# The delta rule's block inverse in quarter products, behind two projections of head 1, with its masks made early

### What is the reference?

```python
def chunk_gated_delta_rule(q, k, v, g, beta):
    ...
    kb, vb = k * bt, v * bt
    ...
    L = jnp.where(strict, jnp.einsum('bhnid,bhnjd->bhnij', kb, k) * decay, 0.0)
    T = lax.linalg.triangular_solve(L + eye, jnp.broadcast_to(eye, L.shape), left_side=True,
                                    lower=True, unit_diagonal=True)
    u = T @ vb
    w = T @ (kb * jnp.exp(gc)[..., None])
    A = jnp.einsum('bhnid,bhnjd->bhnij', q, k) * decay
    ...
    def step(state, inp):
        qd_i, kd_i, u_i, w_i, a_i, gl_i = inp
        v_new = u_i - jnp.einsum('bhcd,bhde->bhce', w_i, state)
        o = jnp.einsum('bhcd,bhde->bhce', qd_i, state) + jnp.einsum('bhcj,bhje->bhce', a_i, v_new)
        state = state * gl_i[..., None, None] + jnp.einsum('bhcd,bhce->bhde', kd_i, v_new)
        return state, o

def token_mixer(x, w_in, conv_w, a_log, dt_bias, norm_w, w_branch_a, w_branch_b, w_out):
    proj = x @ w_in
    (q_a, k_a, v_a, q_b, k_b, v_b, z_b, a_b, b_b, gate_a, gate_b) = jnp.split(
        proj, np.cumsum(IN_SIZES)[:-1].tolist(), axis=-1)
    y_a = moba_attention(heads_a(q_a), heads_a(k_a), heads_a(v_a)).reshape(Bsz, S, MOBA_WIDTH)
    y_b = gated_delta_net(q_b, k_b, v_b, z_b, a_b, b_b, conv_w, a_log, dt_bias, norm_w)
    merged = jax.nn.sigmoid(gate_a) * (y_a @ w_branch_a) + jax.nn.sigmoid(gate_b) * (y_b @ w_branch_b)
    return merged @ w_out
```

### What does the change do?

The inverse keeps the 64 by 64 quarters apart: up to 64 wide, all operands hold only the two quarters on the diagonal (`LM`, `W`, `TI`, `UH`), each multiplied on its own half of the partitions; the last level computes only the quarter off the diagonal. The masks of two levels are made ahead of time, together. The 16 by 16 blocks are brought in by SyncE alone, u16 first. The query and key projections of head 1 stand before the inverse; its value projection, its scores and its gate stand behind the scan, around the mean squares. In the scan, waits are by group, and `S1` times `qd1` stands before the product with `R`. At the start x is loaded ahead of the a and b columns, whose split is made later, and one of nine opening products is dropped. A ScalarE helper `query_key` holds what its `attend` had inline. Declarations of buffers and the copies of head 1 that follow from the order are left out below.

```diff
@@ sync @@
         sp.dma_start(const[:, 0:P], table[:, 0:P]).then_inc(ident_in, 16)
-        sp.dma_start(w_ab[:], w_in_v[:, :, COL["ab"]:COL["ab"] + 16]).then_inc(wab_in, 16)
         for n in range(2):
             sp.dma_start(x_nat[:, :, n * 512:(n + 1) * 512], x_v[:, :, n * 512:(n + 1) * 512]).then_inc(x_in[n], 16)
+        sp.dma_start(w_ab[:], w_in_v[:, :, COL["ab"]:COL["ab"] + 16]).then_inc(wab_in, 16)
...
-            if n == ATT_TILES + 7:
-
-                sp.wait_ge(t16_set, 1)
-                sp.dma_start(t16.rearrange("r m i j -> (r m) i j"), tblk[:]).then_inc(t16_out, 16)
+            if n == ATT_TILES + 9:
+
                 sp.wait_ge(t16_set, 2)
                 sp.dma_start(u16.rearrange("r m i j -> (r m) i j"), ublk[:]).then_inc(u16_out, 16)
-                sp.wait_ge(clear16, 2)
-                sp.wait_ge(t16_out, 16)
-                for r in range(8):
-                    rows = slice(16 * r, 16 * r + 16)
-                    sp.dma_start(TI[rows, :, :, rows].rearrange("i h t j -> i (h t) j"),
-                                 t16[r].rearrange("m i j -> i m j")).then_inc(t16_in, 16)
+                sp.dma_start(t16.rearrange("r m i j -> (r m) i j"), tblk[:]).then_inc(t16_out, 16)
+                sp.wait_ge(clear16, 1)
+                for home, source, left, landed in ((UH, u16, u16_out, u16_in), (TI, t16, t16_out, t16_in)):
+                    sp.wait_ge(left, 16)
+                    for r in range(8):
+                        rows, inner = slice(16 * r, 16 * r + 16), slice(16 * (r % 4), 16 * (r % 4) + 16)
+                        sp.dma_start(home[rows, :, :, inner].rearrange("i h t j -> i (h t) j"),
+                                     source[r].rearrange("m i j -> i m j")).then_inc(landed, 16)
@@ tensor @@
         attend(0)
+        pe.wait_ge(qk_set, 2)
+        project("qa", 1, bank[0])
+        prob_turn(0)
+        project("ka", 1, bank[1])
...
         for j in range(GROWS):
+            widest = j == GROWS - 1
             for g in range(4):
-                pe.wait_ge(masked, 4 * j + g + 1)
+                if widest:
+                    pe.wait_ge(inv_vec, 8 + g + 1)
+                else:
+                    pe.wait_ge(masked, 4 * j + 2 * (g // 2) + 2)
+                    if j > 0:
+                        pe.wait_ge(inv_vec, g + 1)
                 if j == 0:
                     pe.wait_ge(u16_in, 8 * 16)
                 else:
-                    pe.wait_ge(inv_vec, 4 * j - 3 + g)
                     pe.wait_ge(inv_act, 8 * j - 3 + g)
                 for q in range(4):
-                    last = mm(bank[g][:, q * P:(q + 1) * P], group(LM, g, q), group(U, g, q), start=True, stop=True)
+                    out = slice(q * HALF, (q + 1) * HALF)
+                    if widest:
+                        last = mm(bank[W_BANK[g]][0:HALF, out], group(N, g, q)[HALF:P, 0:HALF], group(U, g, q)[HALF:P, HALF:P],
+                                  start=True, stop=True)
+                    else:
+                        for rows in halves:
+                            last = mm(bank[W_BANK[g]][rows, out], group(LM[:, j], g, q)[rows], group(UH, g, q)[rows],
+                                      start=True, stop=True)
                 last.then_inc(inv_mm, 1)
             if j == 0:
                 pe.wait_ge(t16_in, 8 * 16)
+                pe.wait_ge(probT_set, 1)
+                pe.wait_ge(v_set, 1)
+                pe.wait_ge(qk_set, 4)
             for g in range(4):
                 pe.wait_ge(inv_act, 8 * j + g + 1)
                 for q in range(4):
-                    last = mm(bank[4 + g][:, q * P:(q + 1) * P], group(TI, g, q), group(W, g, q),
-                              start=True, stop=True)
+                    for rows in halves[0:1] if widest else halves:
+                        last = mm(bank[V_BANK[g]][rows, q * HALF:(q + 1) * HALF], group(TI, g, q)[rows], group(W, g, q)[rows],
+                                  start=True, stop=True)
                 last.then_inc(inv_mm, 1)
             for g in range(4):
-                pe.wait_ge(inv_vec, 4 * j + g + 1)
-                if j < GROWS - 1:
+                if j == 0:
+                    pe.wait_ge(inv_vec, g + 1)
                     for q in range(4):
-                        last = tr(bank[g][:, q * P:(q + 1) * P], group(U, g, q), ident)
+                        for rows in halves:
+                            last = mm(bank[W_BANK[g]][rows, q * HALF:(q + 1) * HALF], group(UH, g, q)[rows], ident[rows, rows],
+                                      start=True, stop=True)
+                    last.then_inc(inv_mm, 1)
+                elif j == 1:
+                    pe.wait_ge(inv_vec, 4 + g + 1)
+                    for q in range(4):
+                        last = tr(bank[W_BANK[g]][0:HALF, q * HALF:(q + 1) * HALF], group(U, g, q)[0:HALF, 0:HALF],
+                                  ident[0:HALF, 0:HALF])
                     last.then_inc(inv_mm, 1)
...
+        for h in range(H):
+            mm(bank[2 + h // 4][:, (h % 4) * P:(h % 4 + 1) * P], S1[:, h], qd1[:, h], start=h % 4 == 0,
+               stop=False, skip_group_check=True)
         for n in range(2):
             pe.wait_ge(scan_vec, 2 + 4 * (n + 1))
             heads(lambda h, o: mm(o, U[:, h, 1], R[:, h], start=True, stop=True), bank[n], n)
...
+        pe.wait_ge(vT_set, 1)
+        project("va", 1, bank[1])
+        scores(1)
+        for n in range(4):
+            mean_squares(n)
+        prob_value(0)
+        pe.wait_ge(ga_set, 1)
+        project("ga", 1, bank[3])
+        pe.wait_ge(rms_act, 8)
+        turn_values(1)
+        for h in range(2, H):
             attend(h)
@@ scalar: evictions of the inverse @@
         for j in range(GROWS):
+            rows = halves[0] if j == GROWS - 1 else slice(0, P)
             for g in range(4):
                 act.wait_ge(inv_mm, 12 * j + g + 1)
-                A(heads(W, g), by_head(g), ACT.Copy).then_inc(inv_act, 1)
+                A(heads(W, g)[rows], by_half(bank[W_BANK[g]])[rows], ACT.Copy).then_inc(inv_act, 1)
@@ vector: masks before the 16 by 16 blocks (next_level(1) inside them), additions of the inverse @@
+        def next_level(j):
+
+            for t in range(TT):
+                for rows in halves:
+                    v.tensor_tensor(LM[rows, j, :, t], N[rows, :, t, rows],
+                                    levels[rows, 4 + j, rows].unsqueeze(1).to_broadcast([HALF, H, HALF]),
+                                    ALU.mult).then_inc(masked, 1)
...
-        for j in range(GROWS):
-            if j < GROWS - 1:
-                for g in range(4):
-                    dve.wait_ge(inv_mm, 12 * j + g + 1)
-                    next_level(g, j + 1)
+        for g in range(4):
+            dve.wait_ge(inv_mm, 5 + g)
+            v.tensor_tensor(heads(UH, g), heads(UH, g), by_half(bank[V_BANK[g]]), ALU.add).then_inc(inv_vec, 1)
+        split_low(ATT_TILES + 8)
+        dve.wait_ge(clear16, 2)
+        dve.wait_ge(inv_vec, 4)
+        for rows in halves:
             for g in range(4):
-                dve.wait_ge(inv_mm, 12 * j + 5 + g)
-                v.tensor_tensor(heads(U, g), heads(U, g), bank[4 + g][:].rearrange("p (h c) -> p h c", h=4),
+                dve.wait_ge(inv_mm, 12 + 5 + g)
+                v.tensor_tensor(heads(U, g)[rows, :, rows], heads(UH, g)[rows], by_half(bank[V_BANK[g]])[rows],
                                 ALU.add).then_inc(inv_vec, 1)
+        split_low(ATT_TILES + 9)
+        for g in range(4):
+            dve.wait_ge(inv_mm, 24 + 5 + g)
+            v.tensor_copy(heads(U, g)[halves[0], :, HALF:P], by_half(bank[V_BANK[g]])[halves[0]]).then_inc(inv_vec, 1)
```

More of the change, by code:

```diff
@@ L28 @@
 LEVELS = 7
+HALF = P // 2
 ALPHA = 2 ** 0.25
@@ L211, in build @@
     AT = at("AT", [P, TT, H, P], place["N"])
[L212 to L215, removed]
+    LM = at("LM", [P, 2, H, TT, HALF], place["AT"])
+    W = at("W", [P, H, TT, HALF], place["LM"])
+    U = at("U", [P, H, TT, P], place["LM"] + 8192)
+    inverse = at("inverse", [P, 2, H, TT, HALF], place["U"])
+    TI, UH = inverse[:, 0], inverse[:, 1]
     nblk = at("nblk", [P, 16, 16], place["szT"])
@@ L227, in build @@
     g_wide = at("g_wide", [P, TT * H, P], place["U"])
-    edist = at("edist", [P, TT * H, P], place["W"])
+    edist = at("edist", [P, TT * H, P], place["LM"] + 8192)
     def heads(t, g):
@@ L236, in c @@
         return a if n is None else a.rearrange("p (n c) -> p n c", n=n)
+    halves = (slice(0, HALF), slice(HALF, P))
     ident, levels = c("ident"), c("levels", LEVELS)
@@ L240, in build, with by_half @@
     four = [P, 4, P]
+    def by_half(t):
+        return t[:, 0:4 * HALF].rearrange("p (h c) -> p h c", h=4)
     n16, t16, u16 = (nc.dram_tensor(name, (8, 16, 16, 16), F32).ap() for name in ("n16", "t16", "u16"))
@@ L384, in build @@
     PASSES = T // SLOTS
+    RMS_BANK = (0, 2, 5, 7)
+    W_BANK, V_BANK = (2, 3, 6, 4), (0, 1, 5, 7)
     block = ctx.enter_context(nc.Block())
@@ L439, in _ @@
```

(113 more changed lines are left out.)

2 lines of the change are left out of this document (removed).

### Where does the old version spend its time?

The page is one execution under the profiler, slowest core; times in us unless marked ns, Lnnn a source line. Parts: engine busy times, 40 slices in busy tenths (PEclk is TensorE's granted clock), DMA queues, the critical chain, the costliest instruction groups (busy, mean ns, idle before and its releaser), DMA issues.

```text
span 894.4 us, 14134 instructions
## 1 busy us (share of the span) xinstructions
PE 872.8 (98%) x5422; PEld 601.3 (67%) x5422; DVE 385.0 (43%) x752; ACT 318.2 (36%) x594; POOL 52.3 (6%) x31
## 2 busy tenths in 40 slices
PE   9999998999999999999999999999999999999995
PEld 8999997999999999765545445454544444444442
DVE  5798987357454555662222122122212221222124
ACT  4755554365555444342212212121212121212122
POOL 2454400000000000100000000000000000000001
PEclk9999999999999999999999999999999999999998
DMA  9866271095649765467899999999999999999981
GB/s 270 228 168 173 68 174 22 1 274 153 185 143 362 225 184 162 163 261 309 358 408 402 392 377 389 420 421 422 422 422 422 422 422 422 422 422 422 421 333 50
DMA packets 134707, 261.92 MB, mean 293 GB/s; under 512 B 14240, under 2 KB 107136, under 8 KB 110080
## 3 DMA queue, kind: packets, MB, share of 16 engines
q1 hardware_dynamic: 132480, 261.08, 79.1%
q10 hardware_dynamic: 2176, 0.13, 0.2%
HBM read 259.74 MB, written 1.44 MB: 292 GB/s over the span
## 4 chain that ended last, share of the span: by engine, by line
PE 87%; DVE 7%; ACT 2%; issue 2%; DMA 1%; SPq 0%; ACTq 0%; DVEq 0%
PE bank L527 25%; PE bank L895 25%; PE bank L938 13%; PE bank L866 7%; PE bank L874 7%; DVE wlo L1379 1%; PE bank L816 1%; PE bank L911 1%; PE bank L721 1%; PE bank L714 1%; PE bank L916 1%; ACT whi L1018 1%; PE bank L858 1%; PE bank L602 1%; DMA x_nat<-in_x 1%
## 5 line engine op out<-in xcount | busy, mean ns | idle before, releaser
L895 PE MATMUL bank<-ring,xg 128*64 128x512 f32 x1024 | 225.2, 592 | 0.0
L895 PEld LDWEIGHTS bank<-ring,xg 128*64 128x64 f32 x1024 | 73.5, 137 | 145.7 <-issue 145.6
L527 PE MATMUL bank<-xhi,whi 128*128 128x256 f32 x576 | 167.8, 291 | 0.7 <-DVE wlo L1379 0.5
L527 PE MATMUL bank<-xhi,wlo 128*128 128x256 f32 x576 | 162.9, 283 | 0.0
L527 PE MATMUL bank<-xlo,whi 128*128 128x256 f32 x576 | 162.8, 283 | 0.0
L1018 ACT ACTIVATE whi<-mixw 128x1024 fp32r<-128x1024 f32 x96 | 101.3, 1057 | 60.7 <-PE bank L527 55.4
L1379 DVE TENSOR_TENSOR wlo<-mixw,whi 128x1024 fp32r<-128x1024 f32 x79 | 102.5, 1303 | 41.6 <-ACT whi L1018 41.4
L938 PE MATMUL bank<-ring,hidT 128*64 128x512 f32 x512 | 116.9, 598 | 0.0
L527 PEld LDWEIGHTS bank<-xhi,whi 128*128 128x128 f32 x576 | 110.2, 191 | 1.8 <-issue 1.1
L527 PEld LDWEIGHTS bank<-xlo,whi 128*128 128x128 f32 x576 | 110.4, 192 | 0.4 <-issue 0.2
L527 PEld LDWEIGHTS bank<-xhi,wlo 128*128 128x128 f32 x576 | 110.2, 191 | 0.0
(11 more groups left out here) (283 smaller groups left out, 918.5 us busy)
## 6 DMA issues: line engine op xcount, KB each, us to landing
ring<-in_w_gate_e SPq DMA_DIRECT2D x64, 1024.0 KB, 9.1
ring<-in_w_up_e SPq DMA_DIRECT2D x64, 1024.0 KB, 11.5
ring<-in_w_down_e SPq DMA_DIRECT2D x64, 1024.0 KB, 10.0
mixw<-in_w_in SPq DMA_DIRECT2D x72, 512.0 KB, 5.1
mixw<-in_w_branch_b SPq DMA_DIRECT2D x8, 512.0 KB, 3.9
mixw<-in_w_branch_a SPq DMA_DIRECT2D x8, 512.0 KB, 3.8
mixw<-in_w_out SPq DMA_DIRECT2D x8, 512.0 KB, 4.3
x_nat<-in_x SPq DMA_DIRECT2D x2, 512.0 KB, 4.9
```

The source lines that it names most:

```text
L527: last = mm(dst, left[l], right[r], start=start and n == 0, stop=stop and n == 2, skip_group_check=True)
L895: last = mm(bank[0][64 * a:64 * a + 64, :], tokens[:, k, 64 * a:64 * a + 64], ring[:, slot + 3 * a:slot + 3 * a + 2, k * FE:(k + 1) * FE], ...
```

### What were the times without the change?

| what | value |
|---|---|
| time, median of 3 | 896.11 us |
| the profiled execution | 896.2 us, span 894.4 us |
| TensorE products busy | 872.8 us, 98% of the span |
| VectorE / ScalarE / GpSimd busy | 385.0 / 318.2 / 52.3 us |
| granted TensorE clock | 0.994 |

### What was expected?

TensorE was taken to bound the kernel where the change acts. Gains of 6 + 3.0 + 0.4 + 0.5, less 0.4 of new waits in head 1, made 9.5 us: 886.6 us predicted, between 880.5 and 891.5.

### Did it help?

Faster: a run takes 1.8% less time than it did.

The changed kernel takes 880.0 us (median of 4 runs, 879.95 to 880.44) against 895.98 us before in the same comparison (895.37 to 897.29). The ratio is 0.9821, with a 95% interval of 0.9804 to 0.9838: faster by 16.0 us, or 1.8%. The profiled execution has a span of 878.2 us (894.4 us before). TensorE's products are busy for 857.9 us, again 98% of the span.

What follows compares the result with a forecast made beforehand.

Steps and rivals of the forecast that it cites:

- The largest term, the inverse: Inverse, 27.7 us before: 400 records of half the columns; predicted to take 18 to 25 us, saving about 6.
- the start: Kernel start: x issued one transfer sooner, with the first transposes waiting for it; 0.5 us allowed as gain.
- the case in which all small products run one after another: Inverse: if spacing follows the columns, 0.055 us, the 400 records take 22 us; no separate chance given.
- the case in which two halves run side by side: Inverse: five paired phases take 1.8 us instead of 3.5, all records about 13; no separate chance given.
- evictions and additions between the phases: Inverse: these now show, above all the second level's eight additions; 3 to 5 us allowed, an estimate.
- The waits ahead of the inverse: Before the inverse: two head 1 projections cover 3.1 us of waits at unchanged cost; 3.0 us in the sum.
- The scan: Scan: S1 times qd1 covers TensorE's wait for R, a gain of 0.4 us.
- New waits in the next attention head: Head 1: new waits, 0.4 us subtracted from the predicted gain.
- The feared case: Inverse: small records cost 0.11 us whatever their columns; 400 take 44 us, kernel near 909 us; slower by over 0.2%: 0.05.

Runs made afterwards that it cites:

- eight records to a half: Changed kernel with paired-phase products of the inverse ordered four upper-half, then four lower-half, within each group, instead of alternating: 882.38 us, ratio to before 0.9845.

### Why the forecast of faster was right and its size was wrong

The forecast was 886.6 us with a range of 880.5 to 891.5; the kernel took 880.0 us (0.9821 of before, 0.9804 to 0.9838). The direction was right. The largest term, the inverse, was sized at half of what it is, and the start was forecast as a gain and is a loss.

**Main cause: quarter products that run in pairs.** The two traces differ by 16.2 us. Of these, 12.9 are in the inverse of the delta rule's triangular matrices, which took 27.72 us before and 14.80 after. The products are 64 by 64, and the two halves of a matrix lie on different rows and different output partitions. Alternated in the queue, 64 of them take 1.87 us, 0.029 us each, while the last level, which uses one half at a time, needs 0.058 us each. With the same products reordered so that a whole phase runs on the upper half and then on the lower, the inverse took 22.64 us, 0.57 of it a new wait, and the kernel 888.59 us, 8.6 us more. Without that wait pairing is worth 7.3 of the 12.9 us. It is worth somewhat more in truth, since about three pairs still ran side by side at each change of half. The other 5.6 are the two waits that went (1.85 us) and 3.8 us of work that is smaller even one half at a time. Most of that is the last level, which computes one quarter and takes 3.7 us instead of 7.2.

The Trainium skill, on the page "TensorE: Matmul & The Clock Gate", section "Part 3: Packing small matmuls — row/col tiling", says that small products with different tile positions run in the array at the same time, with starts about 4 ns apart. The trace agrees in kind, with 6 to 7 ns between the two of a pair.

**The step that failed: the inverse in 18 to 25 us, saving about 6.** It took 14.80 us and saved 12.9. Two parts of the step went wrong. It gave the case in which all small products run one after another (22 us) the same weight as the case in which two halves run side by side (13 us), though every paired phase had separate rows and separate outputs. The paired case was the truth, and its 13 us were near the 14.80 measured. And it added 3 to 5 us for evictions and additions between the phases, where the trace has 0.1 us of idle time in the products of the inverse. Four groups hand over one by one, so ScalarE and VectorE (0.37 to 0.42 us a group) keep up with a group that takes 0.47 us. The eight half-size additions of the second level, 3.19 us in all, start while that level's products still run and end under the 16 transposes and the first products of the last level; no wait of TensorE was left.

**The waits ahead of the inverse: right.** The prediction put 3.0 us on two projections of the next attention head, moved ahead of the inverse to cover 3.1 us of waits; the stretch ahead of the inverse became 3.36 us shorter. With the projections put back behind the scan, waits of 3.8 us came back in the inverse, and the kernel took 886.85 us, 6.9 us more. Two of its four runs took 884.89 and 885.24 us, about 5 more. The other two took 888.46 and 888.69 us at a lower mean granted clock (0.990 against 0.996 and 0.995): in the one that was profiled TensorE ran at 1.2 GHz from about 152 to 160 us, behind the waits, which cost 3.0 us. That a wait can bring this had not been thought of.

**The scan: right.** 0.4 us were put on the wait for R, covered by a product moved ahead of it; the scan became 0.74 us shorter and has no wait. Which edit gave the other 0.3 was not tried.

**The start: wrong.** Half a microsecond of gain was expected from loading x before the a and b columns. Against the first trace of the kernel before, 0.46 us seem gained at 34 us and 2.05 us lost at 128 us. A second trace of that kernel puts this right: it is at the same work at 33.05 us (34.15 in the changed kernel) and at 128.28 us (129.80). So the start loses 1.1 us against this trace, and the whole front up to 128 us loses 1.5 us against it and 2.05 against the first. The rows show a wait of 1.17 us of TensorE at 9.29 us for the low part of the a and b columns, whose split the change also made later. All six traces with that edit have it (1.17 to 1.34 us); the two of the kernel before do not. With only the load of these columns put back in front, the wait stayed and the time did too (879.58 us, 0.9804 to 0.9837 of before against 0.9804 to 0.9838). With the split put back the kernel was not run, so that this would win the microsecond is not shown. The masks made early are not the cause: made late, they left the stretch from 44 to 130 us at 85.95 us (85.86; the second trace of the kernel before has 85.67).

**New waits in the next attention head: none.** 0.4 us were allowed for what its projections, now apart, would wait for; from the scan to the residual products the two kernels differ by 0.07 us.

**The feared case** that a small record keeps a fixed 0.11 us did not come about: that price was read from transposes with 16 moving columns but 128 weight columns, and the quarter products have 64 of each. The trace of the kernel before already held the answer in part. With 128 weight columns its products start 0.11 us apart both with 16 moving columns (the sums of `decay_g` with ones, 22.1 us) and with 128 (the turns of `g_wide` behind them), so the moving columns do not set the price there (start, length, work; the length of one record is not the distance to the next):

```profile
22.10 0.37 PE L575 MATMUL bank<-decay_g,ones 128*128 128x16 f32 x2
22.32 3.82 PE L579 MATMUL bank<-const,g_wide 128*128 128x128 f32 x32
```

Quarter products with other numbers of moving columns were not tried.

Summed against the first trace: -3.36 ahead of the inverse, -12.92 in it, -0.74 in the scan and +2.05 in front make -15.0 us, and 1.3 us go with a stretch at 1.2 GHz behind the residual products that the changed kernel's trace lacks. Against the second trace, with no such stretch there, the same stages make 16.0 us, all of the difference. So the work and the waits that the change took away account for the whole gain, and what differs between two traces of one kernel, the clock included, only shifts about 1 us of it from stage to stage. Against the terms of the forecast the inverse gave 6.9 us more, and the front, which was to gain 0.5, lost 1.5 to 2.05.

The mean granted clock was 0.992 to 0.994 in the sixteen executions of the kernel before that were recorded with it, and 0.996 or 0.997 in the four of the changed kernel. The traces with one slow stretch have 0.994, the changed kernel's without one 0.996. By this measure the kernel before had at least one such stretch each time and the changed kernel none; only the two traces of the former and the one of the latter show it directly. Whether the removed waits are the reason is not shown: the kernel with its masks made late, whose waits differ little from the changed kernel's, had one in its profiled run (0.994).

### What carries over to other kernels?

When small products are cut to half the rows and half the outputs, put the two halves next to each other in the queue: alternated they cost 0.029 us each here, and in long runs on one half 0.058. Where row and output ranges are disjoint, take the paired case as the likely one and look for the handing over by groups before allowing for waits. A wait of two microseconds ahead of dense work can cost more than itself, since the clock may fall behind it, as it did in one trace of two here and, by the granted clock, in two runs of four with the projections put back; independent projections placed there covered 3 us of waits. Take two traces of the kernel before: stages of one kernel differed here by up to 1.6 us between traces whose spans agree within 0.2.

### What did the runs show of the hardware?

- Two products of 64 by 64 on different rows and outputs start together (0.006 to 0.007 us apart), and each half takes a new one every 0.058 us.
- TensorE does not start them strictly in program order. With eight records to a half, upper-half records of the next phase started ahead of lower-half records that came before them (L751 at 144.69 us, L739 at 144.74 us), and 16 records took 0.575 us where strict order without overlap needs 0.93. The Trainium skill's page "TensorE: Matmul & The Clock Gate" says, in "Part 3: Packing small matmuls — row/col tiling", that matmuls are "strict FIFO, no reordering", and in "Architectural detail: the array is 16× 32×32, not 1× 128×128" that the queue is a partial reorder window for weight loads; by the start times here the products of the other half pass too, and the measurement decides.
- The clock of TensorE falls to 1.2 GHz behind waits, in some runs and at varying places: behind waits of 1.21 and 2.27 us in the second trace of the kernel before (granted clock 0.50 from 139.4 to 142.6 us), where the first trace has waits of 1.00 and 2.08 us and no fall; behind waits of 1.31, 0.43, 1.36 and 0.71 us with the projections moved back (0.50 from 152.8 to 159.2 us). In the changed kernel, whose TensorE is busy for 8.00 of 8.00 us from 131 to 139 us, it stays at 1.00 there.
- What a fall costs depends on what bounds the stage: nothing in the inverse of the kernel before (27.78 against 27.72 us), where VectorE's masks bounded part of it; 1.3 us behind the residual products; 3.0 us in the quarter inverse and the scan.
- Products with 128 weight columns start 0.11 us apart with 16 moving columns as with 128; products of 64 by 64 on one half start 0.058 us apart.
